# Prefetch position of the key weights, order of small steps and score banks in a two-layer decoder step

### What does this kernel compute?

```python
def shared_kv(h, g_kv, w_kv, g_fox_k, w_fg, b_fg):
    hn = rmsnorm(h, g_kv)
    k, v = jnp.split(hn @ w_kv, 2, axis=-1)
    k = rmsnorm(k.reshape(B, S, FOX_HEADS, FOX_HEAD_DIM), g_fox_k)
    v = v.reshape(B, S, FOX_HEADS, FOX_HEAD_DIM)
    logf = jax.nn.log_sigmoid((hn @ w_fg + b_fg).astype(jnp.float32))
    return k, v, logf

def decoder(x, ...):                       # once for the prompt, once for the sample rows
    for l in range(2):
        z = rmsnorm(h, g_mix[l]) @ w_in[l]             # 1024 -> 512 token half | 512 memory half
        if l == 0:
            tok = pool_mix(...)                        # causal pooling
        else:
            q = rmsnorm(z_tok per head, g_fox_q)
            tok = fox_attention(q, k_all, v_all, f_q, f_all, q_pos, k_pos)
        mo = mem_attention(rmsnorm(z_mem per head), mem_k[l], mem_v[l])
        h = h + jnp.concatenate([tok, mo], axis=-1) @ w_out[l]
        h = h + swiglu(rmsnorm(h, g_ffn[l]), w_gu[l], w_down[l])     # inner width 2816
        if l == 0:
            k_new, v_new, logf_new = shared_kv(h, ...)  # sample: after 2048 rows gathered by page_table
            f_all = jnp.cumsum(logf_all, axis=1)

def fox_attention(...):                    # logit[t,s] = q.k / 8 + f_q[t] - f_k[s], causal softmax
```

### Which lines change?

The second load of `wkv` is issued by GpSimd at feed-forward unit 48 of the second pass, in place of behind the pass. `tile_end` is done one chunk later on PE and ScalarE, that of the last tile behind the loop. `step_mask` is the first operation of VectorE in a key chunk. The score blocks of the prompt attention use banks (1, 3) and (2, 0) in turn in place of (2, 3) and (0, 1). Two waits are added for the staging buffers: ScalarE's on `kb16` of two chunks before, GpSimd's on `vp` of the chunk before.

```diff
--- before.py
+++ after.py
@@ -159,7 +159,7 @@
 SUMS = (6,)
 SIDE = (4,)
 TINY = (2, 6)
-SCORE = ((2, 3), (0, 1))
+SCORE = ((1, 3), (2, 0))
 CHUNKS = (4, 5, 6, 7, 0, 1, 2, 3)
 IPB = {4: 0, 5: 1, 6: 2, 7: 3, 0: 0, 1: 1, 2: 0, 3: 1}
 NSUM = {0: 9, 1: 22, 2: 30}
@@ -980,12 +980,13 @@
                     column_sums(i + 1, TINY)
                 elif i == 3 and t == 0:
                     spread_rstd(0, SIDE)
+            if q >= 4 and KVCH[q - 3][1] == 3:
+                tile_end(KVCH[q - 3][0])
             if q >= 3:
                 keys(*KVCH[q - 2])
-                if KVCH[q - 2][1] == 3:
-                    tile_end(KVCH[q - 2][0])
             if q <= 16:
                 side_slot()
+        tile_end(3)
 
         def project_chunk(J, c):
             key = ("ip", 1, J, c)
@@ -1405,6 +1406,8 @@
                     w.wait_ge(*T.at("kss", ("k",) + KVCH[q - 1]))
                 e.activation(out=ktmp2[:, :], in_=B.t(kk_)[:, :], func=AF.Square, scale=r).then_inc(*B.drain(kk_))
                 w.wait_ge(*B.filled(kv))
+                if q > 2:
+                    w.wait_ge(*T.at("kb16", ("k",) + KVCH[q - 2]))
                 w.wait_ge(*stg_free(("sv", i, t)))
                 e.activation(out=stg_t(("sv", i, t))[:, 0:512], in_=B.t(kv)[:, :], func=AF.Identity, scale=r).then_inc(*B.drain(kv))
 
@@ -1734,10 +1738,11 @@
                                             *(T.inc("cum", nb) if k == 3 else T.inc("lfr", (nb, k))))
                         w.wait_ge(*(T.at("cum", nb) if k == 3 else T.at("lfr", (nb, k))))
 
-        def slot():
+        def slot(masked=False):
             s = count["slot"]
             count["slot"] += 1
-            step_mask(s - 2)
+            if not masked:
+                step_mask(s - 2)
             step_bias(s)
             step_keys(s)
             step_output(s - 2)
@@ -2035,6 +2040,8 @@
             e.memset(Vp[i][:, :, :, 64:65], 1.0)
 
         for q in range(1, 19):
+            if q <= 16:
+                step_mask(count["slot"] - 2)
             if 2 <= q <= 17:
                 scaled(q - 1)
             if q <= 16:
@@ -2052,7 +2059,7 @@
                     scaled_rows(i + 1, range(t * 4 - 8, t * 4 - 4))
                 elif i == 3:
                     spread_norm(0, range(t * 2, t * 2 + 2))
-                slot()
+                slot(True)
 
         def turn(J, c):
             key = ("ot", J, c)
@@ -2343,6 +2350,9 @@
             elif u == 45:
                 w.wait_ge(*B.filled(("gu", 0, 19, 3, 1)))
                 load_half("wkv", wkv, w_kv, 1)
+            elif u == 48:
+                w.wait_ge(*B.filled(("gu", 0, 21, 3, 1)))
+                load_half("wkv", wkv, w_kv, 0)
             if u in SLOTS[1]:
                 slot()
 
@@ -2351,14 +2361,14 @@
             u = ("k", i, t)
             k8 = lambda x: x[:, 0:512].rearrange("p (h d) -> p h d", h=8)
             w.wait_ge(*T.at("kn1", u))
+            if q > 1:
+                w.wait_ge(*T.at("vp", KVCH[q - 1]))
             w.wait_ge(*stg_free(("sk", i, t)))
             e.tensor_tensor(out=k8(stg_t(("sk", i, t))), in0=k8(ktoks[q % 2]),
                             in1=vecs[:, V_GFK:V_GFK + 64].unsqueeze(1).to_broadcast([128, 8, 64]), op=ALU.mult).then_inc(*T.inc("kn", u))
 
         ffn_weights(0, sample_weights)
         ffn_weights(1, sample_chain)
-        w.wait_ge(*B.filled(("gu", 0, 21, 3, 1)))
-        load_half("wkv", wkv, w_kv, 0)
         w.wait_ge(*B.filled(("dn", 0, 5, 3, 7)))
         load_sq("w1in", w1in, w_in[1])
         for q in range(1, 18):
```

### What did one profiled run look like?

One profiled execution on the slowest core, in us unless ns is written; L12 is line 12 of the kernel. 1 busy time (PEld: TensorE's weight loads), 2 busy tenths in 40 slices (PEclk: granted clock), 3 DMA queues, 4 the chain that ended last, 5 costly groups with the idle time before them and its releaser, 6 DMA issues.

```text
span 2167.8 us, 43122 instructions; the slowest of 8 cores (2153.8 to 2167.8 us)
## 1 busy us (share of the span) xinstructions
PE 1843.0 (85%) x15161; PEld 995.3 (46%) x15368; DVE 962.1 (44%) x1950; ACT 859.9 (40%) x1601; POOL 482.1 (22%) x532
## 2 busy tenths in 40 slices
PE   4567777899989999995877787878789999998998
PEld 3333333455445545543544344535344555454655
DVE  2344543554343455364554343422435534545444
ACT  2243444411324333422536656677543243232211
POOL 0012222111113223223441021222122333221110
PEclk9678878999999999997888998998899999999999
DMA  9813333796848667658672142555567777764992
GB/s 207 185 28 53 49 45 45 99 136 89 125 68 123 108 104 103 98 88 145 139 140 44 30 61 41 79 71 80 81 86 115 102 107 108 111 88 61 192 163 73
DMA packets 188168, 209.80 MB, mean 97 GB/s; under 512 B 13132, under 2 KB 125900, under 8 KB 187963
## 3 DMA queue, kind: packets, MB, share of 16 engines
q0 software_dynamic: 173152, 175.29, 57.1%
q1 hardware_dynamic: 14811, 31.74, 4.3%
HBM read 360.69 MB, written 20.51 MB: 176 GB/s over the span
## 4 chain that ended last, share of the span: by engine, by line
PE 72%; DVE 8%; issue 7%; ACT 7%; DMA 3%; POOL 1%; DVEq 0%; ACTq 0%; SPq 0%; POOLq 0%
PE bank L771 29%; PE bank L787 13%; PE bank L684 3%; PE bank L749 3%; PE bank L1063 2%; PE bank L911 2%; PE bank L524 2%; PE bank L651 2%; DMA stg<-xp 2%; PE bank L996 2%; DVE hT L1659 2%; ACT rstd L1161 2%; PE bank L482 2%; PE bank L1014 1%; PE bank L1037 1%
## 5 line engine op out<-in xcount | busy, mean ns | idle before, releaser
L771 PE MATMUL bank<-xn,wgu 128*128 128x512 bf16 (+1 forms) x3434 | 651.3, 348 | 12.4 <-DVE biasb L1680 4.2
L771 PEld LDWEIGHTS bank<-xn,wgu 128*128 128x128 bf16 x3520 | 312.1, 98 | 328.2 <-issue 16.1
L1659 DVE TENSOR_TENSOR hT<-bank,hT 128x512 f32<-128x512 f32 (+1 forms) x560 | 321.6, 607 | 142.9 <-PE bank L1063 74.9
L1772 DVE TENSOR_TENSOR aT<-bank,sg 128x512 bf16<-128x512 f32 (+1 forms) x220 | 134.1, 612 | 481.8 <-PE bank L771 267.5
L787 PE MATMUL bank<-aT,wdn 128*128 128x512 bf16 (+1 forms) x1713 | 331.3, 350 | 18.9 <-DVE hT L1659 13.0
L2235 POOL DMA_INDIRECT Vr<-cv,idx x128 | 125.1, 978 | 616.7 <-PE bank L684 321.6
L787 PEld LDWEIGHTS bank<-aT,wdn 128*128 128x128 bf16 x1760 | 155.7, 98 | 180.8 <-issue 29.4
L1291 ACT ACTIVATE sg<-bank 128x512 f32<-128x512 f32 (+1 forms) x220 | 116.4, 533 | 273.3 <-PE bank L771 268.5
L1508 ACT ACTIVATE PT<-bank,biasJ 128x512 bf16<-128x512 f32 (+3 forms) x320 | 179.3, 622 | 87.5 <-PE bank L1014 45.0
L2167 POOL DMA_DIRECT2D wgu<-w_gu x88 | 78.7, 901 | 343.4 <-PE bank L771 317.4
L1264 ACT ACT_TABLE_LOAD x55 | 70.6, 1283 | 167.7 <-DVE tmpS L1715 154.0
(11 more groups left out here) (259 smaller groups left out, 2147.9 us busy)
## 6 DMA issues: line engine op xcount, KB each, us to landing
wgu<-w_gu POOLq DMA_DIRECT2D x88, 512.0 KB, 14.6
wdn<-w_down POOLq DMA_DIRECT2D x20, 1024.0 KB
stg<-xp SPq DMA_DIRECT2D x16, 512.0 KB
y_p<-stg SPq DMA_DIRECT2D x16, 512.0 KB
wmkv<-w_mkv POOLq DMA_DIRECT2D x4, 1024.0 KB, 33.7
mks<-cmk POOLq DMA_DIRECT2D x16, 256.0 KB, 5.7
mvs<-cmv POOLq DMA_DIRECT2D x16, 256.0 KB, 4.8
Kr<-cmk POOLq DMA_DIRECT2D x16, 256.0 KB
```

The costliest lines, as they stand in the source:

```text
L771: mm = e.matmul(bk[:, 0:n], lhsT=WGU[l][s][:, kk, half, jj * 128:(jj + 1) * 128], rhs=xn[i][:, kk, :], start=kk == 0, stop=kk == 7)
L1659: e.tensor_tensor(out=hT[i][:, c, :], in0=B.t(key)[:, 0:n], in1=hT[i][:, c, :], op=ALU.add).then_inc(*B.drain(key))
L1772: e.tensor_tensor(out=aT[AT[p][i]][:, 2 * jb + jj, :], in0=B.t(key)[:, 0:n], in1=sg[SGS[(l, j, i)]][:, 0:n], op=ALU.mult).then_inc(*B.drai ...
```

### How fast was the old version?

| what | value |
|---|---|
| device time, median of 3 | 2170.16 us |
| the profiled execution | 2169.4 us |
| its span, slowest core | 2167.8 us |
| spans of all cores | 2153.8 to 2167.8 us |
| mean granted TensorE clock of the cores | 0.923 to 0.931 |
| busy: PE, VectorE, ScalarE, GpSimd | 1843.0, 962.1, 859.9, 482.1 us |

### Faster or slower?

The edit saved 1.2% of the run time.

The changed kernel takes 2141.73 us (median of four runs, 2138.58 to 2150.22) against 2167.38 us for the kernel before in the same series (2164.18 to 2174.38). The ratio is 0.9884 with a 95% interval of 0.9844 to 0.9923: 25.65 us less. Every ratio leaves out the executions in which the cores of a die were disturbed: they showed a lower granted clock and ran longer. The profiled execution took 2138.58 us; its slowest core spans 2137.0 us, and the eight cores average 2131.7 us, against 2161.4 us in the profile before.

What follows compares the result with a forecast made beforehand. PE's own list was taken to set the end where the change acts. Load 15, gapless entry 3, sums and mask 6, banks 6 make 30 us; less 3 for waits that move, forecast 2143 us, range 2129 to 2158.

Steps and rivals of the forecast that it cites:

- the load: Before the key stage: issuing the second half of the key weights before the last down projections ends most of PE's wait, 15 us.
- a PE that enters the stage without a gap: Key stage entry: the first two chunks' projections run at the higher clock, 3.58 us in place of 5.28, worth about 3 us.
- the tile sums: Key stage: of PE's 8.2 us in four waits 6 us can go; counted half, 6 us together with the sample mask.
- the sample mask: Key stage: PE's 6.7 us in two waits can go; counted half, 6 us together with the tile sums.
- the banks: Prompt attention: the second score block goes ahead, the third still waits for the last query chunk; 1.5 us a tile, 6 us.
- waits that move: Deduction from the summed gains of 30 us, for waits that move: 3 us.
- The two waits that the change adds for the staging buffers: ScalarE's and GpSimd's added waits: they are for things already awaited and cost nothing.
- The strongest way to the other side: Key stage: page gathers queue behind weight loads, PE pays 13.4 us at its start and again later; about 2176 us.

### Why was the prediction right, and where its sum was not?

The key stage is the stretch from the first key projection to the first projection of layer 1; begins, lengths and spans are means of the eight cores' profiles where nothing else is said.

**The main cause, the largest single part, is the load.** The second half of the key weights was issued behind the whole feed-forward pass and landed 13.4 us later, while PE stood still for 13.2 to 16.4 us on the eight cores. Issued at 963.3 us, before the last down projections, it was there in time, and PE began the key stage 14.6 us earlier on average (980.2 us in place of 994.8; four more kernels with the early load begin it at 981.9 to 982.7). Put alone into the kernel before, this edit gave a ratio of 0.9945 to it and a 12.9 us earlier begin; taken out of the changed kernel, it brought the begin back to 994.9 us. Averaged over all executions that the ratios use, the mean core span fell by 12.1 us with the edit alone and rose by 11.9 us when it was taken out. The prediction counted 15 us, for a wait that ends: this step was right, its size a little high. It is about four tenths of the 29.1 us by which that average fell in all. The late step mask comes close: put back alone into the changed kernel, it cost 11.2 us.

**The forecast of 2143 us met 2141.73, but three smaller terms were off, and that their errors cancelled was luck.** The prediction took 27 us off 2170.16, and the measured fall was 25.65, from 2167.38.

- The prediction gave 3 us for a PE that enters the stage without a gap and then runs its first chunks at the high clock, 3.6 us in place of 5.3. That step failed: the first key and value projection of the changed kernel took 5.3 us too. The row of 5.28 us that the prediction took for the chunk behind the gap begins at 1021.01 us, some 23 us after PE's wait ended, so it did not show what the gap cost. The stretches around that first projection on core 0 (length, busy time of PE, of its weight load, VectorE, ScalarE and GpSimd, then granted clock, share and rate of DMA):

```profile
978.00:981.50 3.50, 1.59 (x38) 1.11 (x36) 3.48 (x7) 0.00 (x0) 1.57 (x2) 1.00 1.04 159
981.50:985.50 4.00, 3.97 (x11) 1.59 (x12) 0.34 (x4) 3.18 (x7) 1.97 (x3) 0.57 0.87 118
985.50:987.50 2.00, 2.00 (x37) 1.27 (x36) 0.91 (x2) 0.99 (x2) 0.00 (x0) 1.00 1.09 167
```

PE was busy for 1.59 of the 3.5 us ahead, with a gap of 1.9 us for VectorE's copy of transposed keys, and then had 0.57 of its clock for 4 us. With the early load put alone into the kernel before, the stage was no shorter at all, 133.3 us against 132.9; with the load taken out of the changed kernel it was 121.5 against 121.4. The term measured zero.

- For the tile sums (8.2 us of waits, of which 6 can go) and the sample mask (6.7 us) the prediction counted half, 6 us together, as VectorE and ScalarE would hold PE up elsewhere. The stage fell by 11.5 us. Counted in waits the halving was nearly right. Of 15.5 us a core for sums and mask 0.4 was left, but other waits grew: those for ScalarE's squares from 2.7 to 4.6 us, those for VectorE's forget values from 1.4 to 5.3, at two lines. In all, PE's listed waits inside the stage fell by 8.3 us (26.0 to 17.7). What the prediction left out is PE's busy time for the same work, which fell by 3.1 us (106.6 to 103.5) as the granted clock rose from 0.86 to 0.90. With the mask alone put back into the changed kernel, waits rose by 5.0 us and busy time by 4.4, at a clock of 0.85; with the tile sums alone put back, by 4.2 and 1.5. The mask weighs most, for a reason seen in VectorE's list. In the kernel before (timeline of VectorE, core 0):

```profile
1016.28 0.41 DVE L1997 COPY KTp<-bank 128x512 bf16<-128x512 bf16 x1
1016.62 1.66 DVE L1578 TENSOR_SCALAR xk<-hT,vecs 128x512 bf16<-128x512 f32 x4
1018.20 0.18 DVE L1673 TENSOR_TENSOR Ps<-Ps,masks_b 128x64 bf16<-128x64 bf16 x1
```

After:

```profile
997.70 0.19 DVE L1677 TENSOR_TENSOR Ps<-Ps,masks_b 128x64 bf16<-128x64 bf16 x1 [0.17 <-DVE lfg L1736]
997.81 0.69 DVE L1977 TENSOR_TENSOR ktok<-ktok,sm 128x512 f32<-128x512 f32 x1
```

An operation of 0.2 us stood behind the chunk's whole work, and PE waited up to 3.8 us for it on core 0; it now stands ahead. No core lists a wait on that mask in the key stage after.

- For the banks the prediction counted 6 us, 1.5 us a tile, arguing that the third block would wait for the same query chunk. That mechanism was right: the second block went ahead, the third waited, and 2.06 us were gained on the first three blocks. Of them 0.88 us was left five blocks on, as PE ran at half clock for longer. The attention fell by 3.5 us, and by 2.7 us if all seven profiled kernels are grouped by their banks: about half the term. PE's waits at the scores fell by 7.7 us a core, 1.9 us a tile where 1.5 was counted; what the prediction had at nothing is the busy time of PE, which rose by 5.7 us at a mean clock of 0.90 in place of 0.91.

- The prediction took off 3 us for waits that move, from a sum of 30. The four parts as measured, 14.6, 0, 11.5 and 3.5, come to 29.6 us, and nothing was lost behind the attention (630.9 and 630.7 us). The median of the slowest core fell by 25.65 us, less than the mean span's 29.7 and than the 30.8 us of the single profiled executions (2169.4 to 2138.6). Why the slowest core gained less than the mean is not shown; its time varies by 10 us and more between executions of one kernel.

- The two waits that the change adds for the staging buffers were counted as free. No run takes them out, so that is not shown on its own; on no core are they named as what ended a wait of ScalarE or GpSimd for a staging buffer.

**The strongest way to the other side** was a page gather queued behind the weight loads, at 13.4 us each. Two such waits on top of the forecast would give 2143 + 26.8 = 2170 us, and not the 2176 that it named. The waits exist, but small: in and around the key stage of the changed kernel PE waits for gathers on three of eight cores, 8.5 us in all, or 1.1 us a core, the longest 2.4 us. In the four other kernels with the early load it is 0.2 to 2.2 us a core, the longest 3.7 us, and in the two with the late load none.

What the clock did agrees with what the Trainium skill says in "TensorE: Matmul & The Clock Gate", section "A second HAM failure mode: psum-queue depth-cycling": short idle times between groups of matmuls can make the clock swing between its two levels, so that throughput suffers although the median matmul looks the same. The trace agrees: the 512-column matmuls of the key stage keep a median of 379 ns before and after, while a chunk's projection takes 3.6 us in one place and 5.3 in another.

The Trainium skill, in "DMA: Bandwidth & Descriptors", section "Bandwidth", has 6.15 us for a transfer of 1 MB, as the time in which the DMA engines are busy with it. Here the weight half of 1 MB (2 MB read as float32) took 13.4 us from issue to landing behind the pass, beside the input weights' load, and 10.5 us when issued early. The two are not the same span, as the second starts at the issue; for the wait of PE the measured one decides.

### What carries over to other kernels?

When PE stands still for a load, look at what the issuing engine does ahead of it: here the buffer was free 19 us before the load was issued (964.5 and 983.6 us on core 0), and its place in the list held it back, behind gathers that each waited for PE to free their buffers (the last of them 3.85 us). Put such loads, and tiny operations that PE waits for, at the first point of the list where their input is ready. Price a wait on PE by the clock as well: in this key stage each microsecond of listed wait that was put back brought 0.4 to 0.9 us more busy time for the same work (1.5 for 4.2, and 4.4 for 5.0), while in the attention 5.7 of 8 us of waits removed were given back, as the work pulled forward ran at the lower clock. So look at the granted clock of the stretch before you halve or credit a wait.

### What did the runs show of the hardware?

- A stretch of 3.5 us in which PE was busy for 1.59 us, with one gap of 1.9 us, was followed by 4 us at 0.57 of the full clock, much as behind a wait of 16.4 us: the first 16 matmuls of the key stage took 5.31 us behind the short gap, and the 15 on record behind the long wait took 4.96 us. Here the long wait cost its own length and no more: the key stage behind it was as long with it as without (132.9 and 133.3 us, 121.5 and 121.4).
- Parts of one change that remove waits from the same engine in the same stage did not add. The step mask and the tile sums cost 9.5 and 5.9 us when each was put back alone, and 11.5 us together. The load, ahead of that stage, did add: 12.1 us of mean core span when put in alone, 11.9 us when taken out of the whole.
- The DMA engines are busier in the shorter key stage of the changed kernel (0.85 of the time against 0.72; 0.78 with the early load alone), and ScalarE of core 0 waits 5.8 us in two places for a key store to free its staging buffer, against 0.5 us before and 1.7 with the early load alone. What this costs PE is not shown.
